# Two of a modulation group's four slots move behind the statistics of the new x at four of five sublayer boundaries

## What was changed

At the boundaries behind sublayers 1 to 4, PE runs slots 0 and 1 of the group where all four stood, then `pre_stats`, then slots 2 and 3, and then the turn. On ACT the copy to ROWS moves from ahead of the root to behind it; the copy to MOD still follows, ahead of HH. The boundary behind sublayer 0 keeps its order (eight slots early, the copy ahead of the root). The amount of work is the same.

```diff
@@ pre(s), ScalarE
-                if s:
+                if s == 1:
                     mod_rows_out(groups[-1])
                 root(bank[1], D_MODEL, (stat_done, 5 * s + 4))
+                if s > 1:
+                    mod_rows_out(groups[-1])
                 for g in groups:
                     mod_cols_out(g)
                 act.wait_ge(coef_ready, 3 * s + 2)
@@ boundary, TensorE
                     pe.wait_ge(out_done, 4 + 8 * (s + 1))
                     groups = between(s + 1)
-                    for n in range(4 * len(groups)):
+                    early = 8 if s == 0 else 2
+                    for n in range(early):
                         mod_slot(BETWEEN[s], n)
                     for g in groups[:-1]:
                         mod_turn(g)
                     pre_stats(s + 1)
+                    for n in range(early, 4 * len(groups)):
+                        mod_slot(BETWEEN[s], n)
                     mod_turn(groups[-1])
```

## The computation

```python
def adaln(cond, w, b):
    return (jax.nn.silu(cond) @ w + b)[:, None, :]          # w: 1024 x 9216 per layer

def pre_norm(x, mod, j, g):
    return rmsnorm(x, g) * (1 + mod_chunk(mod, 3 * j + 1)) + mod_chunk(mod, 3 * j)

def post_residual(x, out, mod, j, g, w):
    return x + w * mod_chunk(mod, 3 * j + 2) * rmsnorm(out, g)

for l in range(DEPTH):                                       # DEPTH = 2
    x = post_residual(x, swiglu(pre_norm(x, mod, 0, ...), ...), mod, 0, ..., 0.5)
    x = post_residual(x, mixer(pre_norm(x, mod, 1, ...), ...), mod, 1, ..., 1.0)
    x = post_residual(x, swiglu(pre_norm(x, mod, 2, ...), ...), mod, 2, ..., 0.5)
```

## Where the time went without the edit

| what | value |
|---|---|
| time, median of 3 runs | 1956.85 us (1952.62 to 1957.3) |
| span of the profiled execution | 1955.2 us |
| PE busy | 1853.6 us (95%) |
| DVE, ACT, POOL busy | 807.5, 643.7, 150.3 us |
| chain that ended last, PE / DVE / ACT | 88% / 6% / 3% |
| boundaries with one group: RSTD of the post norm starts at | 800.12, 1124.26, 1448.48, 1627.02 us |
| same boundaries: first matmul of the next sublayer starts at | 823.19, 1147.34, 1471.56, 1649.56 us |
| ACT copy to ROWS, PE turn, ACT copy to MOD at 1141 us | 0.36, 0.51, 0.18 us |
| spacing of the starts of lines 379 to 381 at 1148 us and at 1164 us | 0.32 and 0.18 us |

### One profiled run, no edit

The page is one execution under the profiler, slowest core; times in us unless marked ns, Lnnn a source line. Parts: engine busy times, 40 slices in busy tenths (PEclk is TensorE's granted clock), DMA queues, the critical chain, the costliest instruction groups (busy, mean ns, idle before and its releaser), DMA issues.

```text
span 1955.2 us, 25244 instructions
## 1 busy us (share of the span) xinstructions
PE 1853.6 (95%) x10303; PEld 1682.8 (86%) x10303; DVE 807.5 (41%) x1113; ACT 643.7 (33%) x1035; POOL 150.3 (8%) x92
## 2 busy tenths in 40 slices
PE   6899999989999998899999989999998998999996
PEld 4799989688885668699989969998978986999996
DVE  1534423343321646644332264442345456443334
ACT  1533323233332104433322343332334334433332
POOL 0100000210110222300000030000020002000001
PEclk9999999989999899999999999999999999999998
DMA  9433354644436552533335344334343354333310
GB/s 319 138 121 116 128 170 132 209 107 117 78 73 179 168 169 76 172 108 129 120 123 167 107 133 147 129 128 158 124 154 126 117 162 152 122 116 122 119 59 32
DMA packets 256225, 260.35 MB, mean 133 GB/s; under 512 B 6770, under 2 KB 254099, under 8 KB 256147
## 3 DMA queue, kind: packets, MB, share of 16 engines
q1 hardware_dynamic: 251074, 254.02, 40.1%
q0 software_dynamic: 1072, 2.62, 1.8%
q10 hardware_dynamic: 4000, 2.62, 0.4%
HBM read 256.62 MB, written 2.62 MB: 133 GB/s over the span
## 4 chain that ended last, share of the span: by engine, by line
PE 88%; DVE 6%; ACT 3%; DMA 1%; issue 1%; SPq 0%; POOL 0%; ACTq 0%; DVEq 0%
PE bank L365 21%; PE bank L367 21%; PE bank L366 21%; PE bank L1204 9%; PE bank L379 3%; PE bank L380 2%; PE bank L381 2%; PE bank L1420 2%; DVE RSTD L854 1%; DVE X L914 1%; DMA MIX<-in_b_rpb 1%; DVE TT L910 1%; PE bank L1381 1%; PE bank L1314 1%; PE bank L1315 1%
## 5 line engine op out<-in xcount | busy, mean ns | idle before, releaser
L333 DVE TENSOR_TENSOR WL<-RAW,WH 128x1024 fp32r<-128x1024 f32 (+1 forms) x316 | 380.1, 1205 | 798.5 <-ACT WH L319 798.0
L319 ACT ACTIVATE WH<-RAW 128x1024 fp32r<-128x1024 f32 (+1 forms) x344 | 356.7, 1040 | 758.8 <-PE bank L367 685.1
L365 PE MATMUL bank<-HH,WH 128*128 128x384 f32 x1664 | 565.7, 340 | 9.1 <-ACT TT L620 6.0
L366 PE MATMUL bank<-HL,WH 128*128 128x384 f32 x1664 | 563.5, 339 | 0.0
L367 PE MATMUL bank<-HH,WL 128*128 128x384 f32 x1664 | 563.4, 339 | 0.0
L365 PEld LDWEIGHTS bank<-HH,WH 128*128 128x128 f32 x1664 | 312.2, 188 | 13.7 <-DVE WL L333 7.3
L366 PEld LDWEIGHTS bank<-HL,WH 128*128 128x128 f32 x1664 | 312.2, 188 | 0.0
L367 PEld LDWEIGHTS bank<-HH,WL 128*128 128x128 f32 x1664 | 312.2, 188 | 0.0
L365 PE MATMUL bank<-AH,WH 128*128 128x384 f32 x704 | 238.7, 339 | 2.0 <-ACT MOD L559 2.0
L366 PE MATMUL bank<-AL,WH 128*128 128x384 f32 x704 | 238.4, 339 | 0.0
L367 PE MATMUL bank<-AH,WL 128*128 128x384 f32 x704 | 238.4, 339 | 0.0
(11 more groups left out here) (159 smaller groups left out, 1422.9 us busy)
## 6 DMA issues: line engine op xcount, KB each, us to landing
RAW<-in_ffn_w_in SPq DMA_DIRECT2D x88, 1024.0 KB, 5.1
RAW<-in_mod_w SPq DMA_DIRECT2D x72, 1024.0 KB, 5.1
RAW<-in_ffn_w_out SPq DMA_DIRECT2D x32, 1024.0 KB, 5.0
RAW<-in_ab_w_in SPq DMA_DIRECT2D x16, 1024.0 KB, 6.4
RAW<-in_ffn_w_out SPq DMA_DIRECT2D x16, 768.0 KB, 4.2
RAW<-in_cv_w_in SPq DMA_DIRECT2D x12, 1024.0 KB, 5.3
RAW<-in_ab_w_out SPq DMA_DIRECT2D x4, 1024.0 KB, 5.0
RAW<-in_cv_w_out SPq DMA_DIRECT2D x4, 1024.0 KB, 5.2
```

What stands on the lines that cost most here:

```text
L319: e.activation(WH[:, (2 * m + b) % 4, 0:nk, :], RAW[:, p, 0:nk, b * P:(b + 1) * P], ACT.Copy).then_inc(half_hi, 1)
L333: e.tensor_tensor(WL[:, k, 0:nk, :], RAW[:, p, 0:nk, b * P:(b + 1) * P], WH[:, k, 0:nk, :].bitcast(F32), ALU.subtract).then_inc(half_ready, 1)
L365: e.matmul(out, WH[:, k, kk, :], xh(kk), start=(first and kk == 0), stop=False)
L366: e.matmul(out, WH[:, k, kk, :], xl(kk), start=False, stop=False)
```

## On the chip

New time over old: 1.0059, so slower.

The changed kernel takes 1966.26 us (median of 4 runs, 1965.64 to 1968.38); the kernel before took 1957.0 us beside it (4 runs). The ratio is 1.0059, with a 95% interval of 1.0046 to 1.0073: slower by 0.6%. The profiled executions differ by 1966.6 - 1955.2 = 11.4 us.

A forecast was written before the change was run, and what follows sets the result against it. The prediction took the vector chain from RSTD to HL, not PE, to set a boundary's end. Its terms, +2.9 +1.9 -2.8 = +2.0 us, make +8 us over four boundaries: 1965 us, range 1956 to 1975 us.

The forecast's parts named there:

- The 2.9 us: On the chain at a boundary: ACT must wait for slot 3, copy, turn and copy, so HH starts 2.9 us later.
- The early gap drops the clock: PE, mostly idle before the statistics, drops to half clock; the last three statistics make the chain 1.5 to 2 us late.
- the extra 2 us: In slots 2 and 3 behind the statistics: if the low clock reaches them, up to 2 us more lateness.
- The clock gives 2.8 us back at each boundary: First four outputs: two slots in PE's idle stretch ahead of them can save the 2.8 us lost to the low clock.
- the sum per boundary: One boundary: HH's wait +2.9, late statistics +1.9, clock gain -2.8, together +2.0 us; four boundaries make +8 us.
- The way to the other side: Clock holds through early gap and first outputs, hand-overs short: each boundary even or 0.5 us saved, near 1955 us; within 0.3%: 0.30.

## Looking back

### Why the prediction was right, and where its terms were off

The prediction was 1965 us (1956 to 1975) and slower; the measured time is 1966.26 us, where the kernel before took 1957.0 us.

**The main cause: ACT, in program order, may not make HH until slot 3 is done.** This was forecast, as 2.9 us at a boundary; the trace has 3.5 us. Slots 2 and 3, which PE now runs behind the statistics, start with the root and take about 6.2 us; the copy to ROWS, the turn and the copy to MOD take 1.2 us more; HH, which starts 3.85 us behind the root in the kernel before, starts 7.36 us behind it. Over four boundaries that is 14.0 of the 18.0 us by which the first outputs of the sublayers start late. With these copies and the turn moved behind the first HHs, and all else as in the change, the kernel took 1954.61 us beside 1954.77 us for the kernel before (ratio 1.0001), where the change has 1.0059. With ACT's copies behind the root but all slots early it took 1954.88 us beside 1954.14 us (ratio 0.9997). So late copies alone cost nothing, and late slots with the copies out of HH's way cost nothing on balance: the loss lies in a copy that waits for a late slot and stands ahead of HH. "On balance" has two sides: in that run the first outputs still started 6.0 us late over the four boundaries, 4.2 of them by late statistics, and the first four outputs, at the full clock, gave back 7.5 us. The Trainium skill says of ScalarE's and VectorE's queues that they "are strict FIFO" (PSUM — Partial Sum Buffer, Engine vs sequencer instructions); the trace agrees: ACT was idle for 5.61 us ahead of the copy, though the scaled X for HH lay ready for the last 2.3 of them.

The 2.9 us were too small for two reasons. The slots were put at 5.7 us from the spacing of their matmuls, but it takes 6.2 us until ACT has the last sum; and they were to begin 1.1 us behind the start of the last statistics, where even at full clock they begin 1.5 us behind it (1.2 us instead of 1.4 us for the copies and the turn takes little of that back).

**The early gap drops the clock: right, but smaller than forecast.** The forecast was that statistics at half speed make the chain 1.5 to 2 us late; it was 0.6, 1.7, 1.1 and 0.6 us (4.0 in all, where 7.6 were in the sum). The forecast had all of the last three sums of the statistics at half speed. The low stretch starts at another place of the statistics at each boundary and lasted 6.8 us only where the root was 1.7 us late; at the other three it lasted 3.4 us. It ends before slots 2 and 3, so the extra 2 us that were feared there did not come. The price of one sum was off the other way: at the low clock the next one started 2.7 us behind it, where 2.1 us were assumed.

**The clock gives 2.8 us back at each boundary: right at two of four.** The first outputs gave back 2.7, 1.5, -0.2 and 2.6 us, 6.6 us instead of 11.2 us. One reason could be read in the trace of before: at the third of these boundaries its clock was low for about 3.4 us only, where the others had nearly 7, so there was half as much to win; only one boundary had been read. That is no property of the place, though: in the kernel with only ACT's copies moved, whose PE runs the same instructions in the same order, the clock was low for 6.8 us there, and that piece took 1.5 us longer. The other reason was not foreseen: behind slot 3 PE has again 3.0 us with only the turn in them (0.47 us idle, turn 0.61 us, 1.90 us idle), while copies, HH and HL are made, and the clock fell ahead of the first outputs at two boundaries of the change. The Trainium skill says that "the default state is throttled, and activity releases the throttle" (TensorE: Matmul & The Clock Gate, Part 1: The HAM clock gate). The trace of the changed kernel agrees: late in those 3.0 us the granted clock fell from 1.00 to 0.50 (2.4 to 1.2 GHz), with a mean of 0.51 from 1154 to 1157 us, and with PE at work it was at 1.00 again from 1157 us on.

So the sum per boundary, forecast as +2.9 +1.9 -2.8 = +2.0 us, was +3.5 +1.0 -1.6 = +2.9 us in the profiled executions. The errors of the three terms partly cancel, so that the total came so close is in part luck: the medians differ by 9.3 us where 8 us were forecast.

**The way to the other side was wrong in its mechanism.** It said that a clock held at 1.00 through the early gap, with the late slots keeping it up for the first outputs, would make the boundaries even. With idle matmuls in that gap the statistics ended on time and at full clock, and the kernel was still 0.58% slower than before: HH's wait stayed at 3.5 us, and the clock fell in or just ahead of the first outputs at three boundaries instead, which took back most of what the statistics had won (10.3 instead of 11.4 us in the trace). Even at the one boundary where the clock held throughout, the kernel lost 0.7 us. Only with the copies out of HH's way as well did the kernel come out faster, 1949.81 beside 1954.14 us.

**The gap was worth filling, and the change filled it with the wrong work.** Eight matmuls with no purpose in the same gap of the kernel before, on which nothing waits, gave 1946.05 beside 1954.77 us (ratio 0.9962). The change's two slots lie in the same gap and hold up the chain that the gap waits for.

What stays open: why the clock falls, or stays low for longer, at one boundary and not at another with the same instructions and nearly the same idle stretches. The traces show where it fell, and there is one of each kernel, so which boundaries it hit may differ in another execution.

### What to carry to other kernels

Work moved into an engine's idle stretch is free only if nothing on the chain that ends that stretch waits for it; follow its result to the first in-order queue that takes it up, and look at what stands behind it there. If such a consumer can be moved behind the chain's own work, do that in the same edit. Count a gain by the clock at each place by itself, and look at what the move leaves empty: here a gap was closed, and another opened.

### What the runs showed of the hardware

Idle matmuls, whose results nobody reads, can pay: 8 of them at each of four boundaries, 2.9 us of work each time in a gap of 5.3 us, kept the granted clock at 1.00 where it had fallen to 0.50, and took 8.7 us off a median of 1954.8 us (ratio 0.9962). A remaining gap of 3.0 us with a turn of 0.6 us in it is no safe ground: the clock held behind it at two of four boundaries of the change, at one of four with the early gap filled, and at one of four with a single late slot. And the low stretch ahead of the same first outputs lasted 3.4 us in one trace and 6.8 us in another.
